# Hybrid attention step on 8 cores: fewer idle products in front, and the third piece of x and ka loaded and split in two

## The edit

Of the 26 products of ones in front, 20 are left. The piece with k tiles 2 and 3 of x and ka, one load of 1 MB, becomes two loads of 512 KB, each with a semaphore of its own. The first half of ka is split into high and low parts in four steps instead of three, and the list places them accordingly: tile 2's steps by `KA1`, tile 3's by `KA2`.

```diff
-WARM = 26
+WARM = 20
...
 HX0 H0p0 LX0 L0p0
 KA0 HX1 H0p1 LX1 L0p1
-KA1 HX2 HX3 H0p2 LX2 LX3 L0p2
-KA2
+KA1 HX2 H0p2 LX2 L0p2
+KA2 HX3 H0p3 LX3 L0p3
 KA3 HX4 HX5 H1p0 LX4 LX5 L1p0
...
-    PARTS = {0: [(0, 1), (1, 2), (2, 4)]}
+    PARTS = {0: [(0, 1), (1, 2), (2, 3), (3, 4)]}
...
-    XPARTS = [(0, 1), (1, 2), (2, 4), (4, 6), (6, 8)]
+    XPARTS = [(0, 1), (1, 2), (2, 3), (3, 4), (4, 6), (6, 8)]
...
-                        act.wait_ge(s_k0 if (m, i) == (0, 0) else s_xk[3 * m + i], 16)
+                        act.wait_ge(s_k0 if (m, i) == (0, 0) else s_xk[4 * m + i], 16)
```

## The program it belongs to

```python
def rms_norm(x, g):
    xf = x.astype(jnp.float32)
    y = xf * lax.rsqrt(jnp.mean(xf * xf, axis=-1, keepdims=True) + RMS_EPS)
    return (y * g.astype(jnp.float32)).astype(x.dtype)

def branch_inputs(x, g_norm, w_in):
    b, t = x.shape[:2]
    h = rms_norm(x, g_norm) @ w_in
    qa, ka, va, za, qkv_b, zb, qm, zm, gates = jnp.split(h, IN_SPLIT_POINTS, axis=-1)
...
def prompt_layer(x, mem, w, layer):
...
    o_a, o_b = lax.map(block, jnp.arange(t // Q_BLOCK))
...
    mem_kv = memory_kv(mem, g_mem, w_mem_kv)
    o_m = memory_attend(qm, mem_kv)
    h = merge_branches(x, o_a, o_b, o_m, za, zb, zm, gates, w_proj_a, w_proj_b, w_proj_m, w_out)
```

## Baseline

| | us |
|---|---|
| median of 3 runs (lowest to highest) | 239.03 (237.92 to 239.23) |
| the profiled execution | 237.2 |
| its span on the slowest core (core 3) | 235.3 |
| spans of the 8 cores | 231.7 to 235.3 |
| TensorE busy | 222.6 (95%) |
| VectorE busy | 180.0 (77%) |
| ScalarE busy | 146.6 (62%) |

### Profiler output for the unedited kernel

One profiled execution on the slowest core, in us unless ns is written; L12 is line 12 of the kernel. 1 busy time (PEld: TensorE's weight loads), 2 busy tenths in 40 slices (PEclk: granted clock), 3 DMA queues, 4 the chain that ended last, 5 costly groups with the idle time before them and its releaser, 6 DMA issues.

```text
span 235.3 us, 3114 instructions; the slowest of 8 cores (231.7 to 235.3 us)
## 1 busy us (share of the span) xinstructions
PE 222.6 (95%) x1160; PEld 155.1 (66%) x1160; DVE 180.0 (77%) x269; ACT 146.6 (62%) x223; POOL 11.2 (5%) x26
## 2 busy tenths in 40 slices
PE   8999999999999999899978999999999989999891
PEld 8978886877888897584544665746566655755450
DVE  0358994998599994876596997997588788399882
ACT  3366586991851353486556969456784998736552
POOL 4000000000103000006000000000000000000000
PEclk9999999999999999999999999999999999999999
DMA  6999999906967603769999999563798796567301
GB/s 119 310 313 335 368 303 343 319 26 216 281 216 258 210 0 106 253 237 260 312 317 331 344 334 331 170 231 146 234 329 287 241 299 221 178 211 223 149 1 45
DMA packets 9620, 55.34 MB, mean 235 GB/s; under 512 B 1464, under 2 KB 1600, under 8 KB 3846
## 3 DMA queue, kind: packets, MB, share of 16 engines
q1 hardware_dynamic: 8470, 51.87, 66.8%
q0 software_dynamic: 1136, 3.28, 4.6%
HBM read 54.15 MB, written 1.00 MB: 234 GB/s over the span
## 4 chain that ended last, share of the span: by engine, by line
PE 59%; DMA 19%; DVE 9%; ACT 6%; SPq 4%; issue 2%; DVEq 0%; ACTq 0%
PE pj L547 28%; DMA keys_values<-in_x_rows 11%; DMA w_raw<-in_weights 8%; PE o_a L547 6%; DVE w_lo L1106 5%; PE scores L547 5%; PE o_bm L547 4%; ACT w_hi L885 2%; PE o_a L797 2%; PE misc L633 2%; PE probs_turned L774 1%; SPq L400 1%; PE misc L588 1%; DVE after_x L1377 1%; PE o_a L661 1%
## 5 line engine op out<-in xcount | busy, mean ns | idle before, releaser
L1106 DVE TENSOR_TENSOR w_lo<-w_raw,w_hi 128x1024 fp32r<-128x1024 f32 x80 | 93.6, 1217 | 14.7 <-ACT w_hi L885 14.4
L885 ACT ACTIVATE w_hi<-w_raw 128x1024 fp32r<-128x1024 f32 x80 | 79.7, 1051 | 20.8 <-DMA w_raw<-in_weights 20.6
L547 PE MATMUL pj<-w_hi,xoh 128*65 128x512 f32 x88 | 36.0, 409 | 2.0 <-ACT after_r L909 1.1
L547 PE MATMUL pj<-w_lo,xoh 128*65 128x512 f32 x88 | 34.7, 394 | 0.0
L547 PE MATMUL pj<-w_hi,xol 128*65 128x512 f32 x88 | 34.6, 394 | 0.0
L547 PEld LDWEIGHTS pj<-w_hi,xoh 128*65 128x65 f32 x88 | 11.9, 136 | 10.5 <-issue 2.5
L547 PEld LDWEIGHTS pj<-w_lo,xoh 128*65 128x65 f32 x88 | 11.9, 135 | 8.4
L547 PEld LDWEIGHTS pj<-w_hi,xol 128*65 128x65 f32 x88 | 12.0, 136 | 7.0 <-issue 0.2
L1124 DVE SCALAR_TENSOR_TENSOR after_r<-w_raw,tiny,after_r 128x512 f32<-128x512 f32 x21 | 15.7, 750 | 0.6
L1225 DVE SCALAR_TENSOR_TENSOR xl<-after_r,tiny,xh 128x512 fp32r<-128x512 f32 x8 | 5.7, 749 | 10.1 <-ACT xh L915 10.0
L986 ACT ACTIVATE after_m<-misc,tiny 1x512 f32<-1x512 f32 x5 | 3.4, 680 | 13.6 <-PE misc L633 13.6
(11 more groups left out here) (359 smaller groups left out, 446.0 us busy)
## 6 DMA issues: line engine op xcount, KB each, us to landing
w_raw<-in_weights SPq DMA_DIRECT2D x40, 1024.0 KB, 7.9
after_r<-in_x_ka SPq DMA_DIRECT2D x3, 1024.0 KB, 12.9
keys_values<-in_x_rows SPq DMA_DIRECT2D x4, 512.0 KB, 23.3
m_raw<-in_mem_t SPq DMA_DIRECT2D x1, 1024.0 KB, 28.4
keys_values<-in_mem_rows SPq DMA_DIRECT2D x1, 1024.0 KB, 11.0
after_r<-in_x_ka SPq DMA_DIRECT2D x2, 256.0 KB, 4.5
after_r<-in_x_ka SPq DMA_DIRECT2D x1, 512.0 KB, 7.5
keys_values<-in_pair_rows SPq DMA_DIRECT2D x1, 512.0 KB
```

The costliest lines, as they stand in the source:

```text
L547: last = pe.matmul(to, a, b, start=(kt == 0 and n == 0), stop=(kt == KT - 1 and n == 2))
L885: act.activation(w_hi[:, IN_SLOT[m], a:b, :], src, ACT.Copy).then_inc(s_hi, 1)
L1106: dve.tensor_tensor(w_lo[:, IN_SLOT[m], a:b, :], raw, w_hi[:, IN_SLOT[m], a:b, :].bitcast(f32), ALU.subtract).then_inc(s_lo, 1)
```

## Measured

Slower: a run takes 6.7% more time than it did.

| | kernel before | changed kernel |
|---|---|---|
| median (lowest to highest), us | 239.03 (237.92 to 239.53), 5 executions | 255.50 (254.38 to 258.34), 5 executions |
| ratio of the changed kernel to the one before | | 1.0675, 95% interval 1.061 to 1.074 |
| profiled execution: its time, us | 237.2 | 255.5 |
| profiled execution: spans of the 8 cores, us | 231.7 to 235.3 | 233.3 to 253.7 |
| profiled execution: mean granted clock of the 8 cores | 0.986 to 1.000 | 0.871 to 0.993 |

What follows compares the result with a forecast made beforehand. The slowest core was taken as held by the last load of x by rows, landing at 35.43 us; 1.4 us gained early turn into waiting there, summing to 0 to -0.4 us: 238.8 us, range 237.2 to 240.1.

Steps and rivals of the forecast that it cites:

- go straight on at the same pace: First 16 us: after the shorter block of idle products ends at 8.7 us, TensorE continues without a gap, at unchanged pace.
- its rival for the other side: Rows of x land about a microsecond earlier, slowest core is like core 7, whole 1.4 us stay: 237.6 us; faster 0.25.
- The idle products: Front of the kernel: six fewer products of ones, 12 records fewer, end the block about 1.1 us sooner, at 8.7.
- The wait ahead of the third k tile: Products of ka: the smaller load has the third tile ready before it is wanted, removing the wait of 0.3 us.
- The gain of 1.4 us that doesn't reach the end: Products of ka end about 1.4 us earlier, but what follows the row norms starts when it did.
- a longer wait ahead of the row norms: At the product laying out the row norms, TensorE's wait for VectorE grows from 0.5 to about 1.9 us.
- a gain of 0 to 0.4: Whole kernel: the sum of the forecast, 0 to -0.4 us on the time.

## Looking back

### Why the prediction was wrong

**The main cause.** The changed kernel was 16.5 us slower because TensorE's granted clock fell to 0.81 on some pairs of cores for about 160 us, from 16 to 175 us in its profile. Fallen cores needed 251 to 254 us, the cores at full clock in the same execution 233 to 238 us, and those of the kernel before 232 to 235. With x made zero, and every instruction, wait and load kept, no pair of 24 fell and the kernel took 240.5 us. So the fall hangs on the values made from x, and the order of the work alone doesn't bring it; that TensorE's products on them set it off, and not another engine's work on them, is argued and not shown. The Trainium skill, "TensorE: Matmul & The Clock Gate", section "Seeing it yourself", tells of a peak-current limiter that takes a whole die of four cores to 13/16 of the clock while the load lasts, and that all-zero operands don't trip. The level (13/16 is 0.8125, measured 0.81) and the zero operands (0 of 24 pairs) agree with it. Two things differ, and the measurement decides: here pairs of cores fell, as 2 and 3 with 0 and 1 at full clock, and the clock came back near 175 us though TensorE was busy 42.6 of the 43 us behind it. No run here measures a current, so that this limiter is at work stays not shown.

**The fall is not the change's alone.** In the first comparison none of the five executions of the kernel before fell (237.9 to 239.5 us) and all five of the changed kernel did. On four chips where it ran beside these experiments the kernel before fell in 37 of 40 executions, in 83 of 160 pairs, and took 252.3 to 253.7 us in the median. What was compared first was a kernel at full clock with a kernel at a fallen one, so most of the 16.5 us is not a cost of the changed schedule. Cores that kept their clock, on the two chips where both kernels ran side by side, needed 235.7 and 235.8 us in the changed kernel and 234.7 and 234.3 in the one before, 0.4% and 0.7% apart. Fallen cores were 1.2% and 1.5% apart: 253.6 and 253.9 us against 250.5 and 250.2, at a mean granted clock of 0.873 against 0.881 on both.

**The step that failed.** The forecast let TensorE "go straight on at the same pace" and took every later duration at full clock. On a fallen core one k tile of ka took 3.15 us instead of 2.72, and between 17 and 174 us TensorE got through 663 records, where a core at full clock in the same execution got through 759. The range, 237.2 to 240.1, and its rival for the other side (237.6 us) had no room for a clock that falls, since every slice of TensorE's clock on the page of before was at full. The trace of one execution without a fall can't show one.

**The idle products.** The forecast had the shorter block of idle products end at 8.7 us, after the first data at 7.9, with TensorE going straight on. That was so on three of eight cores, where the block ended at 8.5 to 8.7 us. On the five others it ended at 7.5 to 8.0 us and TensorE then waited 0.36 to 1.57 us for the data: on core 0 the block ended at 1.11 + 6.37 = 7.48 us and the wait was 0.36. On these five the first load sets the start of the real products. The end at 9.79, from which the forecast counted down, was one core's; over the eight cores of the kernel before it lay between 8.65 and 10.09 us.

**The wait ahead of the third k tile.** It was forecast to vanish, 0.3 us on the slowest core. In the changed kernel no core had it, where six of eight had had 0.16 to 1.40 us; on core 0 the third tile started at 13.91 with no wait, against 15.37 before. That step held.

**The gain of 1.4 us that doesn't reach the end.** The products of ka were to end 1.4 us sooner and the gain to be lost again in a longer wait ahead of the row norms. On the four cores at full clock they ended at 30.4 to 31.3 us, against 31.8 to 33.1 on the eight cores before; the medians are 1.4 us apart, as forecast. The gain was given back mostly in a wait that the forecast did not have, in the middle of the first block of `va`: all four cores wait there, 0.43 to 1.67 us, for a low part of the weights that VectorE begins at 32.3 to 33.5 us, no earlier than the 31.9 to 33.0 of the kernel before, where no core waits. The wait ahead of the row norms, which was to grow from 0.5 to 1.9 us, was 0.50 us at most. The row norms start at 37.0 to 38.3 us, against 37.1 to 38.4. So the place was wrong and the outcome, that the gain is lost, right. By the end the cores at full clock had lost 1 to 1.5 us, on the two chips above, where a gain of 0 to 0.4 had been expected.

**What that last microsecond is.** Cores that did not fall lost their clock for short spells. On core 0 of the changed kernel it stood at 0.50 (1.2 GHz) from about 121 to 127.5 us, shortly after a wait of TensorE of 1.27 us; the kernel before had 1.00 on its core 0 from 100 to 150 us:

```profile
121.00:127.50 6.50, 6.50 (x20) 3.88 (x19) 3.92 (x5) 0.38 (x1) 0.00 (x0) 0.50 1.02 326
...
100.00:150.00 50.00, 47.36 (x207) 28.05 (x207) 36.15 (x57) 33.64 (x50) 3.73 (x5) 0.93 0.92 295
...
100.00:150.00 50.00, 48.16 (x226) 28.76 (x225) 39.66 (x65) 34.00 (x50) 3.74 (x5) 1.00 0.96 305
```

The first two rows are of the changed kernel, the last of the one before. In that execution core 0 (0.93 in this stretch) ended at 237.5 us and core 5 (0.97) at 236.1, while cores 1 and 4 (1.00) ended at 233.5 and 233.3, inside the 231.7 to 235.3 of the kernel before. Such spells are not the whole of it: on the two chips where both ran, cores of the same mean granted clock (1.00, 0.993, 0.986, 0.979 and 0.973) needed 0.7 to 1.3 us more in the changed kernel, by the medians of each group, though the smallest hold two or three cores of the changed kernel. Where that goes, and whether the change makes the short spells more frequent, stays open.

**What the runs took away.** That the missing wait brings the fall: with 20 idle products alone two pairs fell between 20 and 22 us in spite of waits of 1.0 to 1.9 us ahead of the third k tile, and the changed kernel with such a wait put back fell in 3 of 4 executions. That the shorter block of idle products does: alone it had 25 of 48 pairs fallen, and the kernel before on the same two chips 36 of 72. That the loads and the finer split do: alone they had 7 of 20, against 13 of 28, in five and seven executions.

**What stays open.** The whole change had 35 of 48 pairs fallen on the two chips with both kernels, the kernel before 47 of 88; on one the difference is 3 of 10, on the other 1 of 10, and the first comparison, 12 of 20 against none of 20, leans the same way. Pairs of one execution may hang together; if whole executions are shuffled between the two kernels on each of the two chips, a difference as large comes up in about 3 of 100 shuffles. So this is a hint that the change, as a whole, raises the odds, and not shown. Why the kernel before had no fall in the first comparison is not known. What decides in an execution which pairs fall, and when, is not known either: in the profiled executions the falls came near 16, 21, 44 (twice) and 105 us.

### What to carry to other kernels

Read the granted clock of every core before any difference of a multi-core kernel is explained: one pair of cores at 0.81 costs 16 to 19 us here, where the change was expected to move 1.4 us, and hides what the change does. Compare cores at the same clock, count fallen cores over many executions and on more than one chip, and never take a single profiled execution as proof of a cause. To tell a clock that the data bring down from a schedule that is slow, run the same instructions on zero operands.

### What the runs showed of the hardware

- The granted clock fell in pairs of cores: 168 of 336 pairs, never one core of a pair alone. In the four profiled executions in which several pairs fell, they were of both dies and fell within 2 us of each other, counted from each core's start (all eight cores near 44 us in one).
- A fall to 0.81 lasted 159 to 161 us in all ten profiled pairs whose fall ended before the kernel did, from near 16 to 175 in one execution and from near 44 to 204 in another, and ended with TensorE as busy as before. Within it TensorE's products of ka took 16% longer.
- It hangs on the data: with zero in place of x 0 of 24 pairs fell, where the kernel before on the same chip had 23 of 44.
- Cores that did not fall had spells at 0.50, with the span longer by some us: a core with one from 121 to 127.5 us ended at 237.5 us, two at 1.00 in that stretch at 233.3 and 233.5.
- It differs between occasions: the kernel before had no fallen pair in its 5 executions of the first comparison, and 0.41 to 0.66 of its pairs fell on the four later occasions, on four chips.
